# A scaled C moved from GpSimd to VectorE, and a third place for conditioning weights

**Profile.** One profiled execution on the slowest core, in us unless ns is written; L12 is line 12 of the kernel. 1 busy time (PEld: TensorE's weight loads), 2 busy tenths in 40 slices (PEclk: granted clock), 3 DMA queues, 4 the chain that ended last, 5 costly groups with the idle time before them and its releaser, 6 DMA issues.

```text
span 1990.0 us, 20832 instructions
## 1 busy us (share of the span) xinstructions
PE 1199.8 (60%) x6615; PEld 707.2 (36%) x6615; DVE 1385.0 (70%) x3361; ACT 424.6 (21%) x906; POOL 1060.8 (53%) x1104
## 2 busy tenths in 40 slices
PE   5989898986797776775567468623224232232333
PEld 2756567745565454443244245400001000000000
DVE  3999865868795555788766775677777767777541
ACT  4113344512342212342100212111111010110000
POOL 1022221004466555667665655767776777777773
PEclk9999999998898888788688779866667556566567
DMA  9465665778999999999999999999999999999996
GB/s 302 125 217 199 211 213 153 254 238 293 366 393 402 398 399 395 406 394 403 405 395 400 375 399 392 398 409 410 387 409 378 407 409 409 410 409 409 409 409 245
DMA packets 260711, 698.21 MB, mean 351 GB/s; under 512 B 23839, under 2 KB 109975, under 8 KB 259247
## 3 DMA queue, kind: packets, MB, share of 16 engines
q0 software_dynamic: 149760, 545.33, 69.4%
q1 hardware_dynamic: 109730, 151.02, 22.5%
q10 hardware_dynamic: 1112, 0.53, 0.1%
HBM read 687.83 MB, written 9.10 MB: 350 GB/s over the span
## 4 chain that ended last, share of the span: by engine, by line
DMA 24%; POOL 20%; PE 12%; issue 12%; DVE 8%; DVEq 1%; ACT 1%; POOLq 0%; ACTq 0%
DMA arena<-in_expert_up_dram,rows 17%; POOL arena L2193 10%; POOL arena L2170 10%; DMA arena<-in_expert_down_dram,expert 6%; PE ps L2515 5%; PE ps L2547 5%; DVE arena L2854 4%; DMA arena<-in_w_branch_b_dram 1%; PE ps L2523 1%; PE ps L2726 1%; DMA arena<-in_expert_up_dram,sample 1%; PE ps L1641 0%; DVEq L2795 0%; DVE arena L2802 0%; DVE arena L2801 0%
## 5 line engine op out<-in xcount | busy, mean ns | idle before, releaser
L2854 DVE CUSTOM_DVE_ANT_0 arena<-arena,ps 128x1024 f32<-128x1024 f32 x512 | 611.8, 1219 | 276.2 <-DMA arena<-in_expert_down_dram,expert 265.8
L2515 PE MATMUL ps<-arena 128*32 128x512 f32 x2048 | 366.1, 849 | 628.1 <-DMA arena<-in_expert_up_dram,rows 628.1
L2193 POOL DMA_INDIRECT arena<-in_expert_up_dram,rows x512 | 490.8, 959 | 309.8 <-PE ps L2515 145.1
L2170 POOL DMA_INDIRECT arena<-in_expert_down_dram,expert x512 | 491.9, 961 | 194.5 <-issue 142.8
L2515 PEld LDWEIGHTS ps<-arena 128*32 128x32 f32 x2048 | 74.6, 136 | 851.9 <-issue 850.0
L2547 PE MATMUL ps<-arena 128*128 128x264 f32 (+1 forms) x1344 | 326.5, 402 | 32.3 <-ACT arena L2252 14.8
L2547 PEld LDWEIGHTS ps<-arena 128*128 128x128 f32 x1344 | 263.0, 199 | 103.3 <-issue 23.1
L2213 ACT ACTIVATE arena<-arena 128x8 f32<-128x8 f32 x65 | 13.5, 208 | 576.4 <-DVE arena L2854 576.3
L745 PE MATMUL ps<-arena 128*128 128x256 f32 (+1 forms) x544 | 132.4, 399 | 0.8 <-ACT arena L556 0.8
L485 POOL TENSOR_TENSOR arena<-arena 128x512 f32<-128x512 f32 x16 | 20.5, 1282 | 189.6 <-DVE arena L1115 181.7
L745 PEld LDWEIGHTS ps<-arena 128*128 128x128 f32 x544 | 104.3, 196 | 31.5 <-issue 14.0
(11 more groups left out here) (476 smaller groups left out, 1763.8 us busy)
## 6 DMA issues: line engine op xcount, KB each, us to landing
arena<-in_w_in_dram SPq DMA_DIRECT2D x42, 1024.0 KB, 12.6
arena<-in_w_ada_dram SPq DMA_DIRECT2D x32, 512.0 KB, 6.2
arena<-in_w_query_dram SPq DMA_DIRECT2D x16, 1024.0 KB, 18.2
arena<-in_w_ada_dram SPq DMA_DIRECT2D x8, 1024.0 KB, 18.6
arena<-in_w_ada_final_dram SPq DMA_DIRECT2D x16, 512.0 KB, 4.9
arena<-in_w_branch_b_dram SPq DMA_DIRECT2D x8, 1024.0 KB, 14.2
arena<-in_expert_down_dram,expert POOLq DMA_INDIRECT x512, 12.3
arena<-in_expert_up_dram,rows POOLq DMA_INDIRECT x512, 12.2
```

What stands on the lines that cost most here:

```text
L2170: G.indirect_dma_start(U[i], None, down, bass.IndirectOffsetOnAxis(ap=at, axis=0))\
L2193: G.indirect_dma_start(V_at(n, j), None, up, bass.IndirectOffsetOnAxis(ap=at, axis=0))\
L2515: last = mm(ps[32 * j:32 * j + 32, c, :], Z[:, j, m, :], V_at(n, 4 * half + j)[:, c * 512:(c + 1) * 512], start=(p % 4 == 0 and m == 0), s ...
L2854: V.tensor_tensor_reduce(U[i], U[i], row, 1.0, 0.0, ALU.mult, ALU.add, dots[n % 2][:, j:j + 1]).then_inc(s_uused, 1)
```

**Old kernel.**

| | before |
|---|---|
| time, median of 3 (lowest to highest) | 1992.75 us (1991.78 to 1998.01) |
| the profiled execution's own time | 1991.73 us |
| its span | 1990.0 us |
| TensorE matmuls busy | 1199.8 us (60%) |
| VectorE busy | 1385.0 us (70%) |
| GpSimd busy | 1060.8 us (53%) |
| ScalarE busy | 424.6 us (21%) |
| DMA, mean over the span | 351 GB/s |

**Task.**

```python
sc = jax.nn.silu(c)
mod = sc @ w_ada[l] + b_ada[l]                 # (9, 6 * 1024)
sh1, sc1, gt1, sh2, sc2, gt2 = jnp.split(mod, 6, axis=-1)
h = modulate(rmsnorm(x, g_norm1[l]), sh1, sc1)
proj = h @ w_in[l]
...
# SSD, chunks of 128 tokens
cb = jnp.einsum('bcign,bcjgn->bcijg', cm, bm)
y_diag = jnp.einsum('bcijgr,bcjgrp->bcigrp', cb[..., None] * decay, xdt)
...
y_off = jnp.einsum('bcign,bcgrpn,bcigr->bcigrp', cm, h_prev, jnp.exp(cs))
...
shf, scf = jnp.split(sc @ w_ada_final + b_ada_final, 2, axis=-1)
```

**Modification.** The product that scales the second chunk's C moves from GpSimd, where it ran once the decay was there, to VectorE, between `weighted(1)` and `outputs(0)`. The pieces 0 to 23 rotate through three places instead of two; the third lies where the tokens `x` were, and its first load waits until these have been read. Pieces 24 to 47 rotate through the first two.

```diff
-    cring = [mem(F.ring_at + i * D, D) for i in range(2)]
+    cring = [mem(F.ring_at, D), mem(F.ring_at + D, D), mem(Map.GB, D)]
...
-    s_cw = [sem(f"cd_w{i}") for i in range(2)]
+    s_cw = [sem(f"cd_w{i}") for i in range(3)]
...
+    THREE = 24
+    slot_c = [p % 3 if p < THREE else p % 2 for p in range(KD * BATCHES)]
+    nth_c = [slot_c[:p + 1].count(slot_c[p]) for p in range(KD * BATCHES)]
+    loads_at = [[p for p in range(KD * BATCHES) if (p - 3 if p < THREE else p - 2) == q] for q in range(KD * BATCHES)]
...
-                sp.dma_start(cring[n % 2], src).then_inc(s_cw[n % 2], 16)
+                sp.dma_start(cring[slot_c[n]], src).then_inc(s_cw[slot_c[n]], 16)
...
             for n in range(2):
                 load_c(n)
+            sp.wait_ge(s_raw, 10)
+            load_c(2)
...
                 for p in pieces_at.get(n, ()):
-                    if p + 2 < KD * BATCHES:
+                    for later in loads_at[p]:
                         sp.wait_ge(s_cpiece, p + 1)
-                        load_c(p + 2)
+                        load_c(later)
...
-                    pe.wait_ge(s_cw[p % 2], 16 * (p // 2 + 1))
+                    pe.wait_ge(s_cw[slot_c[p]], 16 * nth_c[p])
...
-        @block.gpsimd
-        def _(pool):
-            pool.wait_ge(s_ecs, 1)
-            nc.gpsimd.tensor_tensor(by_group(cs_c), cv[:, 12:16, chunk(1)].unsqueeze(2).to_broadcast([P, NGR, HPG, P]),
-                                    by_group(ecs), ALU.mult).then_inc(s_cs, 1)
...
             weighted(1)
+            tt(by_group(cs_c), cv[:, 12:16, chunk(1)].unsqueeze(2).to_broadcast([P, NGR, HPG, P]), by_group(ecs),
+               ALU.mult).then_inc(s_cs, 1)
             outputs(0)
```

More of the change, by code:

```diff
@@ L752, in proj @@
                     for j in range(4):
-                        last = mm(ps[strip(j, 32), 4, 256:512], cT[:, k, :], cring[p % 2][:, 256 * j:256 * j + 256],
+                        last = mm(ps[strip(j, 32), 4, 256:512], cT[:, k, :], cring[slot_c[p]][:, 256 * j:256 * j + 256],
                                   start=(k == 0), stop=(k == KD - 1))
```

**Predicted.** The prediction took TensorE to set the S5 loop's end, with VectorE waiting for it. Savings of 8 us there and about 1.9 us in the SSD stage, about 10 us, took 1992.75 us to 1983 us, range 1976 to 1991 us.

**Effect.** Change in run time: -0.84%.

| | before | after |
|---|---|---|
| time, median of 4 runs each | 1995.38 us (1991.78 to 1999.53) | 1980.74 us (1978.55 to 1981.96) |
| ratio to before (95% interval) | | 0.9916 (0.9897 to 0.9936) |
| the profiled execution's own time, its span | 1991.73 us, 1990.0 us | 1981.89 us, 1980.1 us |
| TensorE matmuls, VectorE busy | 1199.8, 1385.0 us | 1205.7, 1383.4 us |
| GpSimd, ScalarE busy | 1060.8, 424.6 us | 1054.9, 425.0 us |

The kernel became 14.6 us faster by the medians, and 0.84% of the time before, some 17 us, by the ratio.

The account below looks back on a forecast made before the run.

Parts of the forecast that it names:

- TensorE ends the S5 loop, so its waits come through: S5 loop, 85 to 200 us: VectorE is busier but waits for TensorE, so time saved on TensorE shortens the loop.
- Some landing time stays exposed, and the products will now and then wait for VectorE: S5 loop: why only about 8 of 9.9 us are saved; loads stay partly exposed, products await VectorE's bank release.
- Up to 11.9 us come through before VectorE's own chain bounds: End of the S5 loop: VectorE waits 11.9 us for the last y, so TensorE savings up to that count.
- 8 us of the 9.9 us: S5 loop, 85 to 200 us: the third place saves about 8 of TensorE's 9.9 us of waits for w_ada pieces.
- The move gives 4.2 - 2.3 = 1.9 us: SSD stage: VectorE saves 4.2 us with GpSimd quiet, pays 2.3 us for the moved product; about 1.9 us left.
- The masking is slow beside GpSimd: SSD stage: VectorE's masking took 6.50 us while GpSimd scaled C; the same form took 2.29 us without it.
- Everything behind shifts as a whole: After both stages, expert gathers included: all starts earlier as a whole, by about 10 us.
- The other side: Earlier piece loads delay projection weights, last 24 pieces wait longer, move fails: some 8 us more, 2001 us; slower by over 0.3%: 0.04.

**Why the prediction was right, and where its sizes were off.**

The prediction was 1983 us, about 10 us faster, from two terms: 8 us from the loads that TensorE no longer waits for, and 1.9 us from the move off GpSimd. Measured were 1980.74 us against 1995.38 us, ratio 0.9916 (0.9897 to 0.9936). The direction and the order of the terms held; both terms were too small, mainly for one reason: the prediction put TensorE's clock at nothing, and in both places shorter waits also went with more work at full clock. That 1980.74 us lies only 2.3 us from the forecast is in part luck, as the forecast was counted from 1992.75 us, the median of three runs before, and the four runs gave 1995.38 us; the change itself was under-forecast by 4.6 us.

- *TensorE ends the S5 loop, so its waits come through.* Right, and the main cause of the outcome. With the third place alone the kernel took 0.9946 of the time before (0.9926 to 0.9966), 10.8 us less, and with C's product moved to VectorE alone 0.9979 (0.9963 to 0.9994), 4.2 us less; the product of the two is 0.9925. TensorE's waits for pieces up to 200 us fell from 9.9 to 0.2 us (0.55 us of the 9.9 were for the 26th piece, not for the first 24), and VectorE still waits 10.6 us for TensorE at the loop's end (11.9 us before). The loop took 183.6, 185.6 and 188.9 us in the three profiles with a third place for the first 24 pieces, and 195.8 and 200.3 us in the two without. With the whole change, but the sixteen later of these pieces back on two places, 6.2 us of waits came back (0.2 to 6.4 us up to 200 us), the loop took 195.0 us, and most of the gain went (0.9978 of the time before).
- *Some landing time stays exposed, and the products will now and then wait for VectorE.* Up to 200 us landing time was hidden but for 0.2 us, so less stayed exposed than the prediction allowed for; the waits for VectorE are 1.5 us.
- *Up to 11.9 us come through before VectorE's own chain bounds.* The bound was too low: 12.3 us came off the loop, and VectorE still waited 10.6 us at its end. VectorE's 9.1 us of waits for S5 products went too, so that it came to the last y earlier itself.
- *8 us of the 9.9 us.* The term was mis-sized: the loop became 12.3 us shorter in the profiled pair (195.8 to 183.6 us). The sum of its waits for pieces fell by 9.9 us (19.3 to 9.4 us), the waits for VectorE take back 1.3 us, and two tiles fewer (a tile is 16 matmuls of the projection) ran partly at the lower clock, 1.2 GHz, each 1.7 us longer (5.51 against 3.83 us): 9.9 - 1.3 + 3.4 = 12.0 us. In the six profiles every such tile in the loop stands behind a wait of TensorE and the short product that it held up, and of the 23 longest waits for pieces with a tile behind them, 16 were followed by one. Here a wait cost itself and, often, a slow tile. That the wait brings the slow tile is read from this order; no run changed the clock by itself. "TensorE: Matmul & The Clock Gate" of the Trainium skill, section "HAM oscillation — how this bites in real kernels", describes the same pattern, matmuls that start at the lower clock after waits for data, which are drawn there as about 3 to 5 us long. The trace agrees in the pattern, with 0.68 as the mean granted clock over the tile of 5.51 us, but the wait before that tile was 3.19 us, others with a slow tile behind them were shorter (2.15 us the shortest for a piece), and the piece's product between this wait and its tile still ran at 1.00.
- *The move gives 4.2 - 2.3 = 1.9 us.* Mis-sized by half: the SSD stretch from its first product to its second outputs fell from 28.21 us with the third place alone to 24.25 us with both, by 3.96 us, and with the move alone, at a later start, it took 24.24 us. The two terms were right (4.31 us of blocking gone, 2.2 us for the moved product, from 332.50 to 334.70 us). The rest is TensorE's clock again. With the third place alone, behind 5.92 us of idle time, the transposes of the second chunk's x took 1.97 us, at a mean granted clock of 0.58 from 329.6 to 334.2 us; with both, behind 1.62 us, they took 1.09 us, at 1.00. VectorE, which needs them and the chunk states behind them, then waits 1.19 + 0.50 us instead of 2.06 + 1.48 us, another 1.85 us. 4.31 - 2.2 + 1.85 = 3.96 us. The remaining 1.1 us of the profiled pair (29.30 to 28.21 us) are not the move's: the stretch began at a mean granted clock of 0.59 before (321.10 to 325.23 us), and at 1.00 with the third place alone (313.05 to 317.00 us).
- *The masking is slow beside GpSimd.* True of the kernel before (6.50 us), but not a property of the masking: with the third place alone, GpSimd's product still there, the masking took 2.29 us and the next operation 5.53 us instead of 1.22 us.
- *Everything behind shifts as a whole.* Up to the first gather it did (13.3 us, as much as the 13.4 us at the second outputs). From there to the end the profiles vary by 3.6 us (1523.5 to 1527.1 us), and the profiled pair gave back 3.4 us; the medians are better than the pair.
- *The other side,* that projection weights and the last 24 pieces wait longer: TensorE's waits show none for projection weights, and from 200 us on TensorE waited 9.5 us for pieces before (2.6 and 6.9 us) and 9.2 us after (2.2 and 7.0 us).

**What to carry to other kernels.**

Find out which engine ends a loop not by its busy share (VectorE was the busier one here) but by who waits for whom at the loop's end; there, a load that landed 3 us late cost those 3 us and often a tile at the lower clock behind them, and one more place in the rotation took nearly all of these waits away (9.9 to 0.2 us up to 200 us) and two of three such tiles. An elementwise product on GpSimd beside a busy VectorE with the next step waiting is not free: here it cost VectorE 4.2 to 4.3 us, most of GpSimd's rows of 5.34 to 6.03 us, against 2.2 us for the product on VectorE itself. The loss fell on whichever operation came next, a masking, a subtraction or a tensor_scalar, so look for it in long rows, not in waits.

**What the runs showed of the hardware.**

GpSimd's tensor_tensor of 128x2048 and VectorE's operations with operands in SBUF took turns and did not share. GpSimd's row lasted 5.39 us in the kernel before, 6.03 us with the third place alone and 5.34 us when it was also held back until the masking was done, but from the end of the operation of VectorE already under way to its own end about 4.4 us each time (when held back, from 326.76 to 331.11 us), and VectorE's next operation, a tensor_tensor or a tensor_scalar, ended about its own length after that. Its row shows the time as duration, 4.87 us for a tensor_scalar of 0.69 us, and no wait stands before it. "SBUF — State Buffer" of the Trainium skill, section "Who interferes with whom", says that the port pair of the two engines is an exclusive lock, that the one that issues first holds it for the whole instruction, and that it takes in operations of VectorE with two inputs in SBUF and a tensor_scalar in a two-port mode. By that rule the loss follows GpSimd's product wherever it is placed; the runs agree, with a loss of 4.2, 4.3 and 4.2 us in these three kernels.

Of TensorE's clock, the tile after a wait came at either level in one and the same run: 5.51 us, at a mean granted clock of 0.68, after 3.19 us of waiting, and 3.83 us, at 1.00, after 3.00 us. With that the time of the same loop differed between two profiles, 195.8 and 200.3 us: 1.2 us of the difference are longer waits, and the rest is one more tile and the last y at the lower clock.
